# Output projection of a hybrid decoder layer: fp32 products replaced by three fp32r products of high and low parts

## The chip, the cores and the metric

One core of a Trainium2 chip runs the kernel. The metric is the device time of one execution in microseconds (us); the kernel before was run three times, and its median stands against the runs of the changed kernel. Engines are called by the profile's names: PE is TensorE's matmul side (PEld its weight loads), DVE VectorE, ACT ScalarE, POOL GpSimd, SP SyncE, which issues most DMAs.

## What is computed

The reference is a two-layer decoder trunk over 1024 tokens and 16 meta tokens, of width 1024, all in float32. Layer 0 has two head groups, whose outputs are concatenated and mapped by one output projection, which is what the change is about:

```python
def attn_recurrent_mixer(h, w_in, ..., w_out, topk):
    c_q, k_a, v_a, k_i, w_i, q_b, z_f, i_b, g_b = jnp.split(h @ w_in, splits, axis=-1)
    ...
    o_a = dsa_attention(q_a, k_a, v_a, q_i, k_i, w_i, topk)
    o_b = hgrn2_chunkwise(q_b, logf, k_b, i_b)
    o_b = rms_norm(o_b, onorm_gain) * jax.nn.silu(g_b)
    o = jnp.concatenate([o_a, o_b], axis=-1)
    return o @ w_out
...
    h = layer_norm(ALPHA * h + mix, ln_mix_g, ln_mix_b)
    h = layer_norm(ALPHA * h + swiglu(h, w_gate, w_up, w_down), ln_ffn_g, ln_ffn_b)
```

## The kernel before

The 1040 tokens are cut into nine tiles: tile 0 holds the 16 meta tokens, tiles 1 to 8 hold 128 tokens each (`TILES`, `NT` = 9). `build` runs three stages with a barrier between them.

**Stage 1, `projection`**, multiplies the input with `w_in`, scores and selects the keys. The columns of `w_in` come in twelve slabs of 256 (`SLABS`). A slab is split on chip: ACT copies it to float32r (`hi`, line 514), POOL subtracts the copy from the original (`low`, line 382), and each product is done as three float32r products (lines 498 and 501), 8 x 3 to a unit, after which ACT takes the bank out (line 538, to a scratch tensor in DRAM by a DMA of its own). A Python list `order`, written once, sets the order of work on PE, ACT and POOL: `("slab", u, k)`, `("out", u)`, `("split", j)`, `("low", j)`, and `("test", t, i)`, the rounds of a search for the three last tiles' 256th score, on ACT and DVE in turns. Slabs 2 to 5 are the columns of the recurrence's gates and queries, six units each; the units rotate over eight PSUM banks.

**Stage 2, `mixers`**, goes through steps (M, h): M = 0 to 8 is the query tile, h = 0 to 7 the head, and 14 more steps, (9, h) and (10, h), drain the pipeline. In a step PE does in this order: logits of head h (`qk`, line 1249), one level of the recurrence's gram products (lines 1282 and 1292), a job on the bank `SHARED`, transposes of the probabilities of the step before (`turn`, line 1306), products with the values of the step before that (`pv`, line 1317), and perhaps a quarter of an output projection (`quarter`, line 1242). In step 0 the job on `SHARED` comes after `turn`.

The table in `shared_job` says which job: in steps 0 to 6 of tile M these are `meta` (the meta tokens' probabilities are transposed, line 1191), `out` (the recurrence's output, lines 1211 and 1215), `kT`, `state`, `qa` (queries of the next tile), `ot_att` and `ot_rec` (transposes of the attention half and the recurrent half of tile M - 1, lines 1224 and 1220). The table in `out_job` says where a tile's four quarters of 256 output columns run. All these jobs use one PSUM bank, so each waits on `shared_done` until the job before it has been taken out, by ACT (`off_shared`) or, for a quarter, by DVE (`out_added`, line 1608, which adds it to the residual in `y`).

```python
        jobs = {0: ("meta", m - 1), 1: ("out", m - 1), 2: ("kT", m - 1), 3: ("state", m - 1), 4: ("qa", m + 1), 5: ("ot_att", m - 1),
                6: ("ot_rec", m - 1)}
...
        jobs = {7: (m - 1, 0), 1: (m - 2, 1), 3: (m - 2, 2), 5: (m - 2, 3)}
```

A quarter is 8 float32 products (one for each 128 rows of `w_out`) of the tile's transposed output `oT` with a part of the weights. The parts come in halves of 512 KB into `wq` (`load_w`, line 1007): the first half of the next quarter is asked for when PE has read the first half of this one (`wq_read`), the second when the quarter is done. Tile 7's last two quarters in the order of `LAST_ORDER` and all of tile 8's read whole quarters of 1 MB instead (`wq_last`), which lie in `kaT` and `va` and are fetched at steps (9, 0) and (9, 2), when these are no longer read (`kept_quarter`, line 1048). Tile 8's quarters have banks of their own.

On ACT step 0 is: the softmax's exponential (line 1375), `join` (two copies, line 1466, which bring the recurrence's queries together in `q_past`, once POOL has finished all levels), the copy of the turned probabilities (line 1393), the copy of the `meta` job (line 1440). On POOL the levels of the recurrence are `carry` (lines 1126 and 1130), one a step; in step 6 `begin` of the next tile comes between the carry of that step and the carry of step 7 (lines 1080 and 1097).

**Stage 3, `trunk`**, is SwiGLU, the pooling layer and the second SwiGLU. The change does not touch it.

Of the kernel before, what the change touches and what calls it, by code (L numbers as in the profile page):

```python
# [83 lines left out]
def build(nc, ins, out):  # L84
# [3 lines left out]
    with ExitStack() as top:  # L88
# [32 lines left out]
        with ExitStack() as heads:  # L121
            with ExitStack() as mixer:
# [18 lines left out]
def projection(nc, c, sem, sb, banks, ident, x, meta, w_in_v, ins, score, cqT, kaT, va, y, qz_dram, vg_dram, kiT, masks, w_qa0):  # L141
# [26 lines left out]
    slab_in_va = va[:, :, :].rearrange("p m f -> p (m f)")[:, 0:2 * SLAB].rearrange("p (s k f) -> p s k f", s=2, k=DC)  # L168

# [138 lines left out]
    def _(sp):  # L308
        for m, (t0, n) in enumerate(TILES):
# [12 lines left out]
            if m == 2:  # L322
# [8 lines left out]
                sp.dma_start(w_qi[:, :, :], ins["w_uq_idx"][0].rearrange("(k p) f -> p k f", p=P)).then_inc(w_qi_loaded, 16)  # L331
        for j, (col, _, _, _) in enumerate(SLABS):
# [5 lines left out]
            if j == len(SLABS) - 2:  # L338
                sp.wait_ge(sc_psum, len(units))
            sp.dma_start(slab_raw(j), w_in_v[:, :, col:col + SW]).then_inc(slab_loaded[j % 2], 16)  # L340
            if j == len(SLABS) - 2:
                sp.dma_start(w_qa0, ins["w_uq"][0].rearrange("(k p) f -> p k f", p=P)).then_inc(w_qa_loaded, 16)

    @block.gpsimd
    def _(pool):
# [39 lines left out]
        for what, m, *part in order:  # L385
# [121 lines left out]
    def _(act):  # L507
# [284 lines left out]
def mixers(nc, c, sem, sb, banks, ident, x, meta, ins, score, masks, w_qa0, cqT, kaT, va, y, qz_dram, vg_dram, raw, draw):  # L792
# [33 lines left out]
    u = sb(c, "u", [P, W])  # L826
    lnw = sb(c, "lnw", [P, W])
# [32 lines left out]
    op_psum, op_added = sem("op_psum"), sem("op_added")  # L860
# [102 lines left out]
    def _(sp):
# [36 lines left out]
        def load_w(job):  # L1000
            for kh in range(2):
# [27 lines left out]
        for m, h in steps:  # L1029
# [1424 lines left out]
```

## Time and profile before

| | |
|---|---|
| median of 3 runs | 2518.83 us (2517.43 to 2522.06) |
| the profiled execution | 2517.84 us, with a span of 2516.0 us |
| mean granted TensorE clock | 0.991 |
| busy: PE, PEld | 2440.6 us (97%), 2100.7 us (83%) |
| busy: DVE, ACT, POOL | 1185.0, 962.2, 1051.7 us (47, 38, 42%) |
| HBM | 215.81 MB read, 12.71 MB written |
| stage 1, stage 2, stage 3 | about 0 to 466, 466 to 932, 932 to 2516 us of the span |

The span is the time from the first to the last instruction of the profiled execution; the execution's own time holds 1.8 us more. A float32 product of 128x256 shows as two records, a float32r product as one. Records of PE overlap their successors by the time that a product needs to come out, so the length of a run of products is read from the start of its first to the start of what follows, and a wait is the number in brackets behind a row, with the engine and line that ended it. The granted clock is 1.00 at 2.4 GHz and 0.50 at 1.2 GHz.

### The profile page before, as it was taken

How to read it: one execution, taken by the hardware profiler on the slowest of the kernel's cores; microseconds unless marked ns; L12 is line 12 of the kernel's file. 1: busy time of each engine (PE TensorE's matmuls, PEld its weight loads, DVE VectorE, ACT ScalarE, POOL GpSimd, SP SyncE). 2: the span in 40 equal slices, each digit the busy share in tenths (PEclk: the TensorE clock that was granted, in tenths of full speed). 3: DMA queues.
4: the chain of work that ended last, by engine and by line, in shares of the span. 5: the costliest groups of instructions: out<-in, count | busy, mean ns of one | idle time of the engine just before them, and what ended most of it. 6: DMA issues, size and time to landing. Idle time of an engine off the chain costs nothing.

```text
span 2516.0 us, 35675 instructions
## 1 busy us (share of the span) xinstructions
PE 2440.6 (97%) x13796; PEld 2100.7 (83%) x13796; DVE 1185.0 (47%) x2304; ACT 962.2 (38%) x1630; POOL 1051.7 (42%) x584
## 2 busy tenths in 40 slices
PE   7899999989999989999999999999999999999996
PEld 7889999768888779899998888888888888888885
DVE  6788985445555423333333465323365432232224
ACT  3677783344444224222223433322333322332222
POOL 0433123365544324443443544544444444455432
PEclk9999999899999999999999999999999999999998
DMA  4101330334332334333232323233233333333331
GB/s 140 34 18 35 99 101 31 105 98 130 106 117 90 97 107 120 93 101 93 76 101 84 100 78 107 84 117 92 76 101 101 91 94 101 101 101 105 113 101 42
DMA packets 275000, 231.40 MB, mean 92 GB/s; under 512 B 10768, under 2 KB 255568, under 8 KB 274832
## 3 DMA queue, kind: packets, MB, share of 16 engines
q1 hardware_dynamic: 266640, 220.59, 29.2%
q10 hardware_dynamic: 8192, 8.52, 1.0%
q8 instruction: 111, 1.82, 0.3%
q14 instruction: 57, 0.47, 0.1%
HBM read 215.81 MB, written 12.71 MB: 91 GB/s over the span
## 4 chain that ended last, share of the span: by engine, by line
PE 60%; DMA 1%; ACT 1%; POOL 1%; DVE 1%; issue 0%; POOLq 0%; SPq 0%; ACTq 0%; DVEq 0%
PE banks L2056 38%; PE banks L2090 19%; PE banks L2122 1%; PE banks L1777 1%; DMA last_draw<-in_w_down 0%; PE banks L2081 0%; PE banks L2084 0%; POOL dL L1999 0%; PE banks L2108 0%; DMA cq_raw<-in_w_up 0%; POOL wL L1992 0%; ACT dH L2174 0%; DVE y L2314 0%; ACT hH L1787 0%; DVE n_bn L1686 0%
## 5 line engine op out<-in xcount | busy, mean ns | idle before, releaser
L1992 POOL TENSOR_TENSOR wL<-cq_raw,wH 128x2048 fp32r<-128x2048 f32 x87 | 406.6, 4673 | 528.7 <-ACT wH L2168 528.7
L2056 PE MATMUL banks<-hL,wH 128*128 128x512 f32 (+1 forms) x1760 | 618.9, 352 | 5.5 <-ACT hid L2183 2.8
L2056 PE MATMUL banks<-hH,wL 128*128 128x512 f32 (+1 forms) x1760 | 618.0, 351 | 0.0
L2056 PE MATMUL banks<-hH,wH 128*128 128x512 f32 (+1 forms) x1760 | 616.0, 350 | 0.0
L2056 PEld LDWEIGHTS banks<-hL,wH 128*128 128x128 f32 x1760 | 331.1, 188 | 54.7 <-ACT hid L2183 3.7
L2288 DVE TENSOR_TENSOR hid<-hid,banks 128x512 f32<-128x512 f32 (+1 forms) x110 | 64.3, 584 | 656.8 <-PE banks L2056 560.5
L2056 PEld LDWEIGHTS banks<-hH,wL 128*128 128x128 f32 x1760 | 331.1, 188 | 46.4
L2056 PEld LDWEIGHTS banks<-hH,wH 128*128 128x128 f32 x1760 | 331.8, 189 | 44.9
L1999 POOL TENSOR_TENSOR dL<-last_draw,dH 128x1024 fp32r<-128x1024 f32 x88 | 220.7, 2508 | 311.6 <-ACT dH L2174 311.6
L2314 DVE TENSOR_TENSOR y<-y,banks 128x512 f32<-128x512 f32 (+1 forms) x340 | 232.0, 686 | 183.4 <-PE banks L2090 182.1
L2174 ACT ACTIVATE dH<-last_draw 128x1024 fp32r<-128x1024 f32 x88 | 93.3, 1061 | 496.6 <-PE banks L2090 320.6
L2090 PE MATMUL banks<-dH,hidL 128*128 128x512 f32 x704 | 279.0, 396 | 2.3 <-issue 2.3
L2090 PE MATMUL banks<-dL,hidH 128*128 128x512 f32 x704 | 277.9, 395 | 0.0
L2090 PE MATMUL banks<-dH,hidH 128*128 128x512 f32 x704 | 277.5, 394 | 0.0
L2185 ACT ACTIVATE hidH<-hid 128x512 fp32r<-128x512 f32 (+1 forms) x110 | 60.4, 549 | 384.8 <-DVE hid L2288 384.8
L2168 ACT ACTIVATE wH<-cq_raw 128x2048 fp32r<-128x2048 f32 x87 | 166.1, 1909 | 50.3 <-DMA cq_raw<-in_w_up 41.9
L2090 PEld LDWEIGHTS banks<-dH,hidL 128*128 128x128 f32 x704 | 132.3, 188 | 34.7 <-issue 2.7
L2090 PEld LDWEIGHTS banks<-dH,hidH 128*128 128x128 f32 x704 | 132.7, 188 | 31.4
L2090 PEld LDWEIGHTS banks<-dL,hidH 128*128 128x128 f32 x704 | 132.7, 188 | 30.6
L1126 POOL TENSOR_TENSOR qp<-qp,tot 64x256 f32<-64x256 f32 x112 | 80.4, 718 | 181.1 <-PE banks L1292 176.7
L501 PE MATMUL banks<-shared,hH 128*128 128x256 f32 (+1 forms) x648 | 136.9, 280 | 0.0
L501 PE MATMUL banks<-shared,hL 128*128 128x256 f32 (+1 forms) x432 | 120.7, 280 | 0.0
(278 smaller groups left out, 4128.8 us busy)
## 6 DMA issues: line engine op xcount, KB each, us to landing
cq_raw<-in_w_gate SPq DMA_DIRECT2D x88, 512.0 KB, 4.5
cq_raw<-in_w_up SPq DMA_DIRECT2D x88, 512.0 KB, 6.0
last_draw<-in_w_down SPq DMA_DIRECT2D x88, 512.0 KB, 3.4
w_out_part<-in_w_out SPq DMA_DIRECT2D x60, 512.0 KB, 4.1
va<-in_w_in SPq DMA_DIRECT2D x10, 1024.0 KB, 5.4
va<-in_x SPq DMA_DIRECT2D x8, 512.0 KB, 4.7
vg_scratch<-y ACTq DMA_DIRECT2D x32, 128.0 KB, 1.7
y<-in_x SPq DMA_DIRECT2D x8, 512.0 KB, 8.5
```

The source lines that it names most:

```text
L501: last = nc.tensor.matmul(banks[0:n, bank, 0:SW], h[:, k, a:a + n], w[:, k, :], start=first, stop=stop)
L1126: nc.gpsimd.tensor_tensor(late, late, blocks[r, :, 0, :].to_broadcast([HD, n, 2 ** l]), ALU.mult)\
L1777: last = self.nc.tensor.transpose(self.banks[:, self.bank_of(i), k * P:k * P + n], self.y[0:n, m, kk * P:(kk + 1) * P], self.ident[0:n, 0:n])
L1992: nc.gpsimd.tensor_tensor(wL[:, ff % 2, :, :, :].rearrange("p g k f -> p (g k f)"), raw[:, :, :, :].rearrange("p g k f -> p (g k f)"), wH[ ...
L1999: nc.gpsimd.tensor_tensor(dL[:, ff % 2, :], draw, dH[:, ff % 2, :].bitcast(F32), ALU.subtract)\
L2056: last = nc.tensor.matmul(banks[:, GU + (2 * q + g) % 3, 0:n], wt[:, ff % 2, g, k, :], h[:, k, a:a + n], start=(k == 0 and part == 0), sto ...
L2090: last = nc.tensor.matmul(banks[0:n, DN + num % 3, :], h[:, (2 * g + u) % 3, t0 - ph.t0:t0 - ph.t0 + n], wt[:, u, (j % 2) * 512:(j % 2 + 1 ...
L2168: nc.scalar.activation(wH[:, ff % 2, :, :, :], raw[:, :, :, :], ACT.Copy).then_inc(w_hi, 2)
L2174: nc.scalar.activation(dH[:, ff % 2, :], draw, ACT.Copy).then_inc(d_hi, 1)
L2185: nc.scalar.activation(hidH[:, ff % 3, a - ph.t0:a - ph.t0 + n], hid[:, q % 2, 0:n], ACT.Copy)\
L2288: nc.vector.tensor_tensor(hid[:, q % 2, 0:n], hid[:, q % 2, 0:n], banks[:, GU + (2 * q + 1) % 3, 0:n], ALU.mult)\
L2314: nc.vector.tensor_tensor(at, at, banks[0:n, DN + num % 3, :], ALU.add).then_inc(y_added, 1)
```

## The change

The output projection's float32 products of tiles 0 to 7 become three float32r products each, of a low and a high part of the tile's output with a high and a low part of the weights: low x high, high x low, high x high. Four things go with that.

First, `w_out` is split in stage 1: SP loads it in eight chunks of 512 KB (`load_out`, behind slabs 5 to 8), ACT copies a chunk to its high part after the third and the fifth unit of slabs 2 to 5, POOL subtracts, and one unit later ACT sends both parts, 1 MB, to the DRAM tensor `w_out_split`. The chunks use the buffer `slab_last`, so the wait for the last score moves from slab 10 to slab 5, and slab 10 waits for the stores. Stage 2 loads halves of both parts, 1 MB each, into `wq`.

Second, the output has one buffer for each part in place of two for the whole: ACT copies a transposed half to `oH`, and DVE subtracts it to `oL` (`o_low`), which frees the bank.

Third, the tables move: `ot_att` and `ot_rec` go from steps 5 and 6 to 6 and 7, and a tile's first quarter from step 7 to step 0 of the next tile.

Fourth, only tile 8 keeps float32 products and `wq_last`, with its output in the place of `probs`; its weights are asked for at steps (9, 1) and (9, 3), after the split weights of that step. And `q_past` shares the memory of `u`, with waits that keep the two uses apart.

```diff
 def projection(...)
+    def out_part(c):
+
+        return slab_last[:, c % 2, :, :].rearrange("p k f -> p (k f)").rearrange("p (a f) -> p a f", a=2)
...
+    OUT_WITH = 5
+    first_unit = [min(i for i, u in enumerate(slab_units) if u[0] == j) for j in range(len(SLABS))]
+    split_after = [first_unit[OUT_WITH - 3 + c // 2] + 2 + c % 2 * 2 for c in range(len(OUT_CHUNKS))]
...
             order.append(("out", u))
+            if u in split_after:
+                order.append(("w_out", split_after.index(u)))
+            if u - 1 in split_after:
+                order.append(("w_out_store", split_after.index(u - 1)))
...
+        def load_out(c):
+            q, kh = OUT_CHUNKS[c]
+            if c >= 2:
+                sp.wait_ge(wo_stored[c % 2], 16 * (c // 2))
+            sp.dma_start(out_part(c)[:, 1, :].rearrange("p (k f) -> p k f", k=DC // 2),
+                         w_out_v[:, 4 * kh:4 * kh + 4, q * QW:(q + 1) * QW]).then_inc(wo_loaded[c % 2], 16)
...
             if j == len(SLABS) - 2:
-                sp.wait_ge(sc_psum, len(units))
+                for i in range(2):
+                    sp.wait_ge(wo_stored[i], 16 * len(OUT_CHUNKS) // 2)
...
+            if j == OUT_WITH:
+                sp.wait_ge(sc_psum, len(units))
+            if 0 <= j - OUT_WITH < len(OUT_CHUNKS) // 2:
+                for c in range(2 * (j - OUT_WITH), 2 * (j - OUT_WITH) + 2):
+                    load_out(c)
...
+            elif what == "w_out":
+                pool.wait_ge(wo_hi, m + 1)
+                low = out_part(m)[:, 1, :]
+                nc.gpsimd.tensor_tensor(low.bitcast(F32R), low, out_part(m)[:, 0, :], ALU.subtract).then_inc(wo_lo, 1)
...
+            if what == "w_out":
+                act.wait_ge(wo_loaded[m % 2], 16 * (m // 2 + 1))
+                nc.scalar.activation(out_part(m)[:, 0, :].bitcast(F32R), out_part(m)[:, 1, :], ACT.Copy).then_inc(wo_hi, 1)
+            if what == "w_out_store":
+                act.wait_ge(wo_lo, m + 1)
+                act.dma_start(wo_dram[OUT_CHUNKS[m]], out_part(m)).then_inc(wo_stored[m % 2], 16)
...
 def mixers(...)
+    q_past = u
...
-    q_past = sb(c, "q_past", [P, W])
-
-    oT = sb(c, "oT", [P, 2, DC, P])
-    QW = D // 4
-    wq = sb(c, "w_out_part", [P, 2, DC // 2, QW])
+
+    oH = sb(c, "oH", [P, DC, P], F32R)
+    oL = sb(c, "oL", [P, DC, P], F32R)
+    wq = sb(c, "w_out_part", [P, 2, 2, DC // 2, QW], F32R)
+    oT_last = probs[:, :, 0:DC // 2 * P].rearrange("p a (k t) -> p a k t", k=DC // 2)
...
-        jobs = {0: ("meta", m - 1), 1: ("out", m - 1), 2: ("kT", m - 1), 3: ("state", m - 1), 4: ("qa", m + 1), 5: ("ot_att", m - 1),
-                6: ("ot_rec", m - 1)}
+        jobs = {0: ("meta", m - 1), 1: ("out", m - 1), 2: ("kT", m - 1), 3: ("state", m - 1), 4: ("qa", m + 1), 6: ("ot_att", m - 1),
+                7: ("ot_rec", m - 1)}
...
-        jobs = {7: (m - 1, 0), 1: (m - 2, 1), 3: (m - 2, 2), 5: (m - 2, 3)}
+        jobs = {0: (m - 2, 0), 1: (m - 2, 1), 3: (m - 2, 2), 5: (m - 2, 3)}
...
-                sp.dma_start(wq[:, kh, :, :], w_v[:, kh * 4:kh * 4 + 4, q * QW:(q + 1) * QW]).then_inc(wq_loaded[kh], 16)
+                sp.dma_start(wq[:, kh, :, :, :].rearrange("p a k f -> p a (k f)").bitcast(F32), wo_dram[job % 4, kh]).then_inc(wq_loaded[kh], 16)
...
-            if m == NT and h in (0, 2):
-                for q in LAST_ORDER[h:h + 2]:
-                    sp.dma_start(wq_last[q], w_v[:, :, q * QW:(q + 1) * QW]).then_inc(wl_loaded[q], 16)
             if out_job(m, h):
                 t, q = out_job(m, h)
-                if t < NT - 1 and 4 * t + q + 1 < 4 * (NT - 1) - 2:
+                if 4 * t + q + 1 < 4 * (NT - 1):
                     load_w(4 * t + q + 1)
+            if m == NT and h in (1, 3):
+                for q in LAST_ORDER[h - 1:h + 1]:
+                    sp.dma_start(wq_last[q], w_v[:, :, q * QW:(q + 1) * QW]).then_inc(wl_loaded[q], 16)
...
+                for part, (o, w) in enumerate(((oL, 0), (oH, 1), (oH, 0))):
+                    last = nc.tensor.matmul(banks[0:n, bank, 0:QW], o[:, k, 0:n], wq[:, k // 4, w, k % 4, :],
+                                            start=(k == 0 and part == 0), stop=(k == DC - 1 and part == 2))
...
+                    nc.scalar.activation(oH[:, 4 * half:4 * half + 4, 0:n], o_columns(what, n), ACT.Copy).then_inc(o_hi, 1)
+                    return
...
         def join(m):
 
             act.wait_ge(carried, 3 * levels_to(m, levels_of(m)))
+            act.wait_ge(ln_done, min(m + 2, NT))
...
+        def o_low(what, m):
+            n = TILES[m][1]
+            half = what == "ot_rec"
+            dve.wait_ge(o_hi, 2 * m + half + 1)
+            at = slice(4 * half, 4 * half + 4)
+            nc.vector.tensor_tensor(oL[:, at, 0:n], o_columns(what, n), oH[:, at, 0:n].bitcast(F32), ALU.subtract)\
+              .then_inc(shared_done, 1)
```

PE around the border of two tiles, steps (3, 7) and (4, 0), before: `qa` is the tile's queries, `qp` and `qt` the recurrence's, `probs` the probabilities, `pT` those turned, `oT` the tile's output.

```order
L1306 MATMUL banks<-ident,probs 128x128 x3
L1317 MATMUL banks<-va,pT 128x64 x3
L1242 MATMUL banks<-w_out_part,oT 128x256 x8
L1249 MATMUL banks<-kaT,qaT 128x512
L1249 MATMUL banks<-kaT,qaT 128x16
L1282 MATMUL banks<-qt,key 128x128 x8
L1306 MATMUL banks<-ident,probs 128x128 x3
L1191 MATMUL banks<-ident,meta_probs 128x128
L1317 MATMUL banks<-va,pT 128x64 x3
L1249 MATMUL banks<-kaT,qaT 128x512
```

The same place in the changed kernel, from the gram products of step (3, 7) on; the last two rows are the first of eight such pairs.

```order
L1338 MATMUL banks<-qp,key 128x128 x4
L1264 MATMUL banks<-ident,on 128x128 x4
L1352 MATMUL banks<-ident,probs 128x128 x3
L1363 MATMUL banks<-va,pT 128x64 x3
L1295 MATMUL banks<-kaT,qaT 128x512
L1295 MATMUL banks<-kaT,qaT 128x16
L1328 MATMUL banks<-qt,key 128x128 x8
L1352 MATMUL banks<-ident,probs 128x128 x3
L1235 MATMUL banks<-ident,meta_probs 128x128
L1363 MATMUL banks<-va,pT 128x64 x3
L1287 MATMUL banks<-w_out_part,oL 128x256
L1287 MATMUL banks<-w_out_part,oH 128x256 x2
```

The quarter has moved from ahead of step 0's logits to behind its last products, and the transpose of `on` (`ot_rec`) has come into step 7.

SP at the end of stage 2 before, where a tensor behind the arrow is in DRAM.

```order
L1048 DMA kaT<-in_w_out 128x8x256 x2
L1048 DMA va<-in_w_out 128x8x256 x2
L1060 DMA last_draw<-in_w_down 128x1024
```

And in the changed kernel, from the halves for tile 7's quarter 1 on, which are the last two of the six in the first row.

```order
L1051 DMA w_out_part<-w_out_split 128x2048 x6
L1096 DMA kaT<-in_w_out 128x8x256 x2
L1051 DMA w_out_part<-w_out_split 128x2048 x2
L1096 DMA va<-in_w_out 128x8x256 x2
L1104 DMA last_draw<-in_w_down 128x1024
```

The last tile's weights in `kaT` stand behind the halves for tile 7's quarter 2, and the halves for its quarter 3 stand behind them.

## Rows read from the trace of the kernel before

**Rows 1.** Windows: stage 2 (PE, PEld, DVE, ACT, POOL busy; PEclk; DMA; GB/s).

```profile
466.00:932.00 466.00, 441.93 (x2865) 367.94 (x2865) 225.11 (x495) 178.91 (x460) 221.31 (x303) 0.99 0.36 112
```

**Rows 2.** Timeline (start, length, engine, line): a quarter and its successor; two evictions of stage 1.

```profile
619.90 3.62 PE L1242 MATMUL banks<-w_out_part,oT 128*128 128x256 f32 x16
623.35 1.15 PE L1249 MATMUL banks<-kaT,qaT 128*128 128x512 f32 x4
...
400.71 0.38 ACT L538 ACTIVATE y<-banks 128x256 f32<-128x256 f32 x1 [2.46 <-PE banks L501]
...
414.91 0.38 ACT L538 ACTIVATE y<-banks 128x256 f32<-128x256 f32 x1 [2.46 <-PE banks L501]
```

**Rows 3.** Windows: slabs 2 to 5 of stage 1.

```profile
225.00:325.00 100.00, 100.00 (x660) 99.41 (x659) 87.89 (x273) 77.44 (x141) 21.96 (x5) 1.00 0.29 96
```

**Rows 4.** Timeline: a copy, a subtraction, and DVE's wait at the search's end.

```profile
932.73 1.06 ACT L2204 ACTIVATE wH<-cq_raw 128x1024 fp32r<-128x1024 f32 x1 [15.90 <-PEq L101]
...
247.57 4.62 POOL L382 TENSOR_TENSOR shared<-va,shared 128x2048 fp32r<-128x2048 f32 x1 [19.08 <-ACT shared L514]
...
424.89 1.03 DVE L755 TENSOR_SCALAR_CACHE_REDUCE search_rows<-y,found 128x784 f32<-128x784 f32 x1 [19.69 <-POOL y L409]
```

**Rows 5.** Timeline of PE: first logits of step 1 at M = 2, 4, 6, 8.

```profile
526.42 0.68 PE L1249 MATMUL banks<-kaT,qaT 128*128 128x272 f32 x2
...
613.25 1.21 PE L1249 MATMUL banks<-kaT,qaT 128*128 128x512 f32 x4
...
713.05 1.53 PE L1249 MATMUL banks<-kaT,qaT 128*128 128x512 f32 x4
...
828.76 1.94 PE L1249 MATMUL banks<-kaT,qaT 128*128 128x512 f32 x4
```

**Rows 6.** Timeline of POOL: last piece of the last carry, M = 2 and 4.

```profile
525.79 0.61 POOL L1130 TENSOR_TENSOR key<-key,tot 128x256 f32<-128x256 f32 x1
...
610.93 0.61 POOL L1130 TENSOR_TENSOR key<-key,tot 128x256 f32<-128x256 f32 x1
```

**Rows 7.** Timeline of ACT: joining at M = 4, meta copies at M = 4, 6, 8.

```profile
612.83 1.26 ACT L1466 ACTIVATE q_past<-qp 64x512 f32<-64x512 f32 x2
...
614.50 0.27 ACT L1440 ACTIVATE meta_pT<-banks 128x128 f32<-128x128 f32 x1
...
714.23 0.27 ACT L1440 ACTIVATE meta_pT<-banks 128x128 f32<-128x128 f32 x1
...
830.05 0.27 ACT L1440 ACTIVATE meta_pT<-banks 128x128 f32<-128x128 f32 x1
```

**Rows 8.** Timeline of PE after two waits, and windows behind them (PEclk third from the end).

```profile
61.55 0.69 PE L452 MATMUL banks<-ident,kaT 128*128 128x128 f32 x2 [3.91 <-DVE kaT L661]
...
62.00:66.00 4.00, 4.00 (x21) 4.00 (x20) 3.48 (x4) 1.25 (x2) 4.00 (x1) 0.50 0.02 4
...
939.30 0.39 PE L2056 MATMUL banks<-hL,wH 128*128 128x264 f32 x1 [2.68 <-DVE hL L1796]
...
941.00:944.00 3.00, 3.00 (x16) 3.00 (x15) 0.00 (x0) 0.00 (x0) 0.28 (x1) 0.50 1.20 327
```

**Rows 9.** Timeline of PE: the tail of stage 2.

```profile
900.57 3.62 PE L1242 MATMUL banks<-w_out_part,oT 128*128 128x256 f32 x16
...
911.23 3.72 PE L1242 MATMUL banks<-kaT,oT 128*128 128x256 f32 x16 [1.50 <-ACT oT L1457]
915.54 0.66 PE L1220 MATMUL banks<-ident,on 128*128 128x128 f32 x4 [0.58 <-DVE y L1608]
916.88 0.48 PE L1242 MATMUL banks<-kaT,oT 128*128 128x256 f32 x1 [0.69 <-ACT oT L1453]
```

**Rows 10.** DMA issues (KB, us to landing), and the window while the tail's loads run.

```profile
va<-in_w_in SPq DMA_DIRECT2D x10, 1024.0 KB, 5.4
...
last_draw<-in_w_down SPq DMA_DIRECT2D x1, 512.0 KB, 10.0
...
900.00:906.00 6.00, 5.42 (x24) 4.14 (x23) 1.67 (x4) 0.00 (x0) 0.07 (x1) 1.00 1.10 348
```

More of the change, by code:

```diff
@@ L33 @@
 PG = D // len(POOL_WINDOWS)
+QW = D // 4
+OUT_CHUNKS = [(q, kh) for q in range(4) for kh in range(2)]
 COL_CQ, COL_KA, COL_VA = 0, Q_RANK, Q_RANK + A_WIDTH
@@ L131, in build @@
                 with stage() as c:
-                    projection(nc, c, sem, sb, banks, ident, x, meta, w_in_v, ins, score, cqT, kaT, va, y, qz_dram, vg_dram, kiT, masks, w_qa0)
+                    projection(nc, c, sem, sb, banks, ident, x, meta, w_in_v, ins, score, cqT, kaT, va, y, qz_dram, vg_dram, wo_dram, kiT, masks, w_qa0)
                 with stage() as c:
-                    mixers(nc, c, sem, sb, banks, ident, x, meta, ins, score, masks, w_qa0, cqT, kaT, va, y, qz_dram, vg_dram, raw, draw)
+                    mixers(nc, c, sem, sb, banks, ident, x, meta, ins, score, masks, w_qa0, cqT, kaT, va, y, qz_dram, vg_dram, wo_dram, raw, draw)
             hH = sb(top, "hH", [P, DC, L], F32R)
@@ L138, in build, with projection @@
             trunk(nc, c, sem, sb, banks, ident, ins, y, hH, hL, raw, draw, out)
-def projection(nc, c, sem, sb, banks, ident, x, meta, w_in_v, ins, score, cqT, kaT, va, y, qz_dram, vg_dram, kiT, masks, w_qa0):
+def projection(nc, c, sem, sb, banks, ident, x, meta, w_in_v, ins, score, cqT, kaT, va, y, qz_dram, vg_dram, wo_dram, kiT, masks, w_qa0):
     NX = 3
@@ L215, in projection @@
     dist_done, placed = sem("dist_done"), sem("placed")
+    wo_loaded, wo_stored = ([sem(f"w_out_{k}{i}") for i in range(2)] for k in ("loaded", "stored"))
+    wo_hi, wo_lo = sem("w_out_hi"), sem("w_out_lo")
     stored = [sem(f"stored{i}") for i in range(NS)]
@@ L789, in _, with mixers @@
         linked(nc.vector.tensor_scalar(masks[:, LEVELS, :], xor, 0.0, None, ALU.is_equal))
-def mixers(nc, c, sem, sb, banks, ident, x, meta, ins, score, masks, w_qa0, cqT, kaT, va, y, qz_dram, vg_dram, raw, draw):
+def mixers(nc, c, sem, sb, banks, ident, x, meta, ins, score, masks, w_qa0, cqT, kaT, va, y, qz_dram, vg_dram, wo_dram, raw, draw):
     W = 4 * P
@@ L958, in four, with o_columns @@
         return ap.rearrange("p (f t) -> p f t", f=4)
+    def o_columns(what, n):
+        return four(banks[:, SHARED, :])[:, :, P - n:P] if what == "ot_rec" else four(banks[:, SHARED, :])[:, :, 0:n]
     block = c.enter_context(nc.Block())
@@ L1233, in quarter @@
             for k in range(DC):
-                if kept_quarter(m, q):
-                    w = wq_last[q][:, k, :]
+                if m == NT - 1:
                     if k == 0:
                         pe.wait_ge(wl_loaded[q], 16)
-                else:
-                    w = wq[:, k // 4, k % 4, :]
-                    if k % 4 == 0:
-                        pe.wait_ge(wq_loaded[k // 4], 16 * (4 * m + q + 1))
-                last = nc.tensor.matmul(banks[0:n, bank, 0:QW], oT[:, m % 2, k, 0:n], w, start=(k == 0), stop=(k == DC - 1))
+                    last = nc.tensor.matmul(banks[0:n, bank, 0:QW], oT_last[:, k // 4, k % 4, :], wq_last[q][:, k, :],
+                                            start=(k == 0), stop=(k == DC - 1))
+                    continue
+                if k % 4 == 0:
+                    pe.wait_ge(wq_loaded[k // 4], 16 * (4 * m + q + 1))
+                for part, (o, w) in enumerate(((oL, 0), (oH, 1), (oH, 0))):
+                    last = nc.tensor.matmul(banks[0:n, bank, 0:QW], o[:, k, 0:n], wq[:, k // 4, w, k % 4, :],
+                                            start=(k == 0 and part == 0), stop=(k == DC - 1 and part == 2))
                 if k == DC // 2 - 1:
@@ L1404, in gates @@
                     act.wait_ge(ln_done, m)
+                if m >= 2:
+                    act.wait_ge(shared_psum, nth["out", m - 2])
                 nc.scalar.activation(ut, z, ACT.Abs).then_inc(abs_done, 1)
@@ L1451, in off_shared @@
                 ins_ = nc.scalar.activation(on[:, :], src, ACT.Copy)
-            if what == "ot_rec":
-                ins_ = nc.scalar.activation(oT[:, m % 2, 4:8, 0:n], four(src)[:, :, P - n:P], ACT.Copy)
-            if what == "ot_att":
-                if m >= 2:
-                    act.wait_ge(shared_psum, nth["op", m - 2, 3])
-                ins_ = nc.scalar.activation(oT[:, m % 2, 0:4, 0:n], four(src)[:, :, 0:n], ACT.Copy)
+            if what in ("ot_att", "ot_rec"):
+                half = what == "ot_rec"
+                if m == NT - 1:
+                    act.wait_ge(meta_kept, NU)
+                    act.wait_ge(t_psum, turned_to(NU - 1))
+                    ins_ = nc.scalar.activation(oT_last[:, half, :, :], four(src), ACT.Copy)
+                else:
+                    if m:
+                        act.wait_ge(shared_psum, nth["op", m - 1, 3])
+                    nc.scalar.activation(oH[:, 4 * half:4 * half + 4, 0:n], o_columns(what, n), ACT.Copy).then_inc(o_hi, 1)
+                    return
             ins_.then_inc(shared_done, 1)
@@ L1611, in out_added @@
                 dve.wait_ge(shared_done, nth["op", m, 3])
+        def o_low(what, m):
+            n = TILES[m][1]
+            half = what == "ot_rec"
+            dve.wait_ge(o_hi, 2 * m + half + 1)
+            at = slice(4 * half, 4 * half + 4)
+            nc.vector.tensor_tensor(oL[:, at, 0:n], o_columns(what, n), oH[:, at, 0:n].bitcast(F32), ALU.subtract)\
+              .then_inc(shared_done, 1)
         gates(0, 4)
@@ L1628, in _ @@
                 turned(i - 1)
+            if shared_job(m, h) and shared_job(m, h)[0] in ("ot_att", "ot_rec") and m < NT:
+                o_low(*shared_job(m, h))
             if out_job(m, h):
```

8 lines of the change are left out of this document (4 added, 4 removed).

## The prediction

> **What bounds the kernel now.** I read the busy time by stage first. In the second stage, where every edit of the output projection lies, TensorE is busy 441.93 of 466 us while VectorE, ScalarE and GpSimd each stand under half [rows 1]. So TensorE's own order of work sets the time there, and shorter products count in full as long as nothing makes TensorE wait. Then I read the timeline of single products. One quarter of a tile (8 fp32 products, shown as 16 records) holds TensorE from 619.90 to 623.35, 3.45 us [rows 2]. Last I looked for what is ready late where the change moves work to: the end of step 0 of each tile [rows 5 to 7], the granted clock after waits [rows 8], and the last stretch before the third stage [rows 9, 10].
>
> **The quarters themselves.** A quarter becomes 24 fp32r products of 256 columns. The first stage runs just this: a unit of 24 such products hands its bank to ScalarE every 2.84 us (400.71 to 414.91 are 5 units) [rows 2]. So a quarter saves 3.45 - 2.84 = 0.61 us. 32 quarters change (tiles 0 to 7; the last tile keeps its fp32 products): 19.5 us, of which 17.1 lie in the 28 quarters of tiles 0 to 6, on TensorE's path. The page "FP8 and Floating Point Precision" of the Trainium skill (TensorE Precision Notes) says that a true fp32 product takes four passes, so three single-pass products would take three quarters of 3.45, an estimate of 2.59 us, and the 32 quarters would save 27.5 us; no run here shows 2.59, and the sum goes by the measured 2.84.
>
> **Splitting w_out in the first stage.** Added are 8 loads, 8 ScalarE copies and 8 GpSimd subtractions of 128x1024, and 8 stores of 1 MB on ScalarE's queue. A copy of that size takes 1.06 us; a subtraction of 128x2048 takes 4.62, so half of it about 2.3 [rows 4]. TensorE is busy 100.00 of 100 us there and ScalarE 77.44 [rows 3], so the 8 copies (8.5 us, over some 90 us) just fit. What hides them: eight PSUM banks between TensorE and ScalarE's evictions, GpSimd's 19.08 us of idle time ahead of each split, and 19.69 us that VectorE waits for GpSimd at the end of its search [rows 4], which covers a search that ends later. I take 0; without that cover it is the 8.5 us of copies, and I see no gain there.
>
> **Moving the first quarter to step 0.** All jobs of these steps share one PSUM bank, and each waits until the one before it is taken out. Ahead of the moved quarter stands the turning of the meta probabilities, and ScalarE copies that out only after its softmax, the two joining copies and the copy of the turned probabilities. Before, `out` of step 1 waited for it, with two groups of products in front; now the quarter waits, with nothing behind it on TensorE to run instead. TensorE reaches that point earlier than before: the quarter has left step 7 (3.45 less) and the recurrent half's transpose has come in (about 0.5, from [rows 9]), so 2.95 us before the old start of step 1. That start was 526.42 at M = 2, 613.25 at M = 4, 713.05 at M = 6 and 828.76 at M = 8 [rows 5]. When is the copy there?
> - GpSimd's chain does not shorten, since `begin` stands between its last two levels. It ended at 526.40 and 611.54 [rows 6]. Joining, one copy and the meta copy take 612.83 to 614.77, 1.94 us [rows 7]. M = 2: 528.3 against 523.5, a wait of 4.8. M = 4: 613.5 against 610.3, 3.2.
> - From M = 6 on ScalarE's own chain from step 0's logits decides, and TensorE's path from those logits is unchanged. The copy ended at 714.50 and 830.32 [rows 7], so 1.45 and 1.56 us after the products that it now has to precede [rows 5].
> - Between these I take 4.0, 2.4 and 1.5 for M = 3, 5 and 7.
> Sum of the waits: 4.8 + 4.0 + 3.2 + 2.4 + 1.45 + 1.5 + 1.56 = 18.9. With 17.1 saved the body comes out at **+1.8 us**. The 16 subtractions for `oL` on VectorE lie beside logits and gram products, and joined queries in `u` wait only for steps long past; I take 0 for both, and a few tenths of a us each at most, since VectorE is idle half the stage [rows 1].
>
> **The clock.** After a wait of 3.91 us the granted clock was 0.50 (1.2 GHz) from 62 to 66, and after one of 2.68 us it was 0.50 from 941 to 944 [rows 8]. Half clock for 4 and 3 us costs 2 and 1.5. The waits at M = 2, 3 and 4 are longer than the second of these: 3 x 2 = **+6**, between 0 and 4 each.
>
> **The tail.** From step (9,1) on TensorE has hardly anything but quarters, and all of tile 7's now take split weights: two halves of 1 MB, where a half is asked for only when the quarter before has read it. Before, the last two quarters of tile 7 and all of tile 8 read weights that came early. A 1 MB load takes 5.4 us to land, and 348 GB/s make 3.0 us for each 1 MB behind another; loads of this queue land one behind the other (a 512 KB load took 10.0 us behind 2 MB) [rows 10]. Quarter 1 of tile 7 ended at 904.05 (900.57 + 3.48) [rows 9]; three shorter quarters and a short wait for the addition put it at about 903. Then:
> - the halves for quarter 2, asked for at 901.6 and 903, land at 907.0 and 910.0; quarter 2 ends at 911.4;
> - behind them on the queue go 2 MB for the last tile, to 916.0. The halves for quarter 3 are asked for at 908.4 and 911.4, land at 919.0 and 922.0, and quarter 3 ends at 923.4. Before it was 914.7 (911.23 + 3.45) [rows 9]: 8.7 later;
> - the attention half of tile 8 is now turned after this, not ahead of it: one more transpose and copy, 915.54 to 916.88, 1.3 us [rows 9].
> That makes **+10.0**, and the wait from 911.4 to 919.0 is twice as long as the longest that was followed by half clock here: **+2**. The third stage is unchanged and starts later by the sum.
>
> **Sum:** 1.8 + 6 + 10 + 2 = +19.8 us, about 0.8%. The profiled execution took 2517.84 us, so 2537.6; the median of the runs is 1.0 above it, so I predict **2538.6 us**.
>
> **Rivals.**
> 1. The quarters pay in full: ScalarE has the meta copy out 2.95 us before the old start of step 1, and the tail's weights are there in time. That is the point from which it decides, and [rows 6, 7] say the copy is after that start in six of seven tiles. For it: TensorE full [rows 1]. It gives 2518.8 - 19.5 = 2499. Chance 0.07.
> 2. The split weights are late in all the body, not only in the tail. Each load has doubled to 1 MB, and a half is reloaded only within the quarter. Against it: from the start of step 1 to its quarter there are 6.65 us at M = 4 (613.25 to 619.90) [rows 2, 5], and the second half, asked for when the quarter of step 0 ends, is read 1.4 us later still; a load from an idle queue takes 5.4 [rows 10]. If 24 quarters waited 1.5 us each, +36: 2575. Chance 0.06.
> 3. The waits come as forecast but the clock holds, and the halves of quarter 3 do not stand behind the last tile's 2 MB (6 us less): 1.8 + 4 = +6, 2525. For it: [rows 8] show the clock after two waits only. Against it: the 10.0 us [rows 10]. Chance 0.12.
> 4. The first stage runs over: ScalarE's added copies delay the evictions. +8.5 on top: 2547. Chance 0.05.
> The forecast as such keeps 0.70.
>
> **Numbers.** The forecast's own terms: clock 0 to 4 us at four places around the 8 taken (-8 to +8), tail loads by some 3 us either way, body by 4. So 2525 to 2553, which takes in rivals 3 and 4 and leaves out 1 and 2. A measurement of this kernel can tell about 0.2% (5 us) from no change: faster than 2513.8 only with rival 1, 0.07; within 0.2%, half of rival 3, if the waits come out shorter as well, 0.06; slower with all else, 0.70 + 0.06 + 0.06 + 0.05 = 0.87.
>
> **What would show it.** Right: a quarter takes 2.8 us from first to last start; in step 0 of M = 2 to 8 TensorE waits just ahead of the quarter, released by ScalarE's meta copy, falling from about 5 to 1.5 us; the granted clock shows 0.5 behind the first of them; in the tail a wait of some 7 us ahead of tile 7's last quarter, released by a DMA; the third stage starts some 20 us later. Wrong: no waits of TensorE at step 0 (then rival 1), or waits for weights in the middle tiles (rival 2), or the second stage starting later than before (rival 4).

## The result and the profile after

The changed kernel takes **2536.2 us** (median of 4 runs, 2535.77 to 2537.69) against 2519.26 before (4 runs): a ratio of 1.007, 95% interval 1.0058 to 1.0082, so 17 us slower. Predicted were 2538.6. The profiled execution took 2536.29 us with a span of 2534.5; it grew by 18.5, where the sum said 19.8.

Three points of the second stage split this up: the start of its first product of logits (474.49 before, 475.13 after), of its last one (886.08 and 895.51) and of the third stage's first product (932.75 and 952.02). I call the first interval the body and the second the tail. The body grew by 8.79 us, the tail by 9.84.

Windows of the second stage after (columns as in [rows 1]), then the window of slabs 2 to 5 ([rows 3]):

```profile
466.00:951.00 485.00, 435.80 (x3121) 376.79 (x3121) 234.52 (x511) 179.98 (x459) 221.85 (x303) 0.95 0.52 182
225.00:325.00 100.00, 100.00 (x662) 99.41 (x661) 84.83 (x248) 74.74 (x133) 35.52 (x12) 1.00 0.56 199
```

TensorE is busy 6.1 us less than in [rows 1], in a stage that is 19 us longer, and the mean clock fell from 0.99 to 0.95: the products did become shorter, and the time went to waits and half clock (0.50, 1.2 GHz). In slabs 2 to 5 of the first stage it still has no gap.

Timeline of PE after: the first product of the quarter in step 0, M = 2 to 8, and the logits behind it at M = 2 and 6.

```profile
530.55 0.40 PE L1287 MATMUL banks<-w_out_part,oL 128*16 128x256 f32 x1 [4.94 <-ACT meta_pT L1488]
535.57 0.62 PE L1295 MATMUL banks<-kaT,qaT 128*128 128x272 f32 x2
575.40 0.58 PE L1287 MATMUL banks<-w_out_part,oL 128*128 128x256 f32 x1 [4.18 <-ACT meta_pT L1488]
622.69 0.39 PE L1287 MATMUL banks<-w_out_part,oL 128*128 128x256 f32 x1 [2.95 <-ACT meta_pT L1488]
672.81 0.38 PE L1287 MATMUL banks<-w_out_part,oL 128*128 128x256 f32 x1 [2.26 <-ACT meta_pT L1488]
723.34 0.38 PE L1287 MATMUL banks<-w_out_part,oL 128*128 128x256 f32 x1 [1.34 <-ACT meta_pT L1488]
726.31 0.59 PE L1295 MATMUL banks<-kaT,qaT 128*128 128x512 f32 x1
777.87 0.39 PE L1287 MATMUL banks<-w_out_part,oL 128*128 128x256 f32 x1 [1.25 <-ACT meta_pT L1488]
837.49 0.39 PE L1287 MATMUL banks<-w_out_part,oL 128*128 128x256 f32 x1 [1.45 <-ACT meta_pT L1488]
```

The group of these products (busy, mean ns of one | idle before them, by releaser) sums the stage's waits:

```profile
L1287 PE MATMUL banks<-w_out_part,oL 128*128 128x256 f32 (+1 forms) x256 | 81.4, 318 | 28.5 <-ACT meta_pT L1488 18.4 <-DMA w_out_part<-w_out_split 9.9 <-ACT state_added L1497 0.2
```

18.4 us are released by ScalarE's meta copy: the seven waits above. 9.9 are released by loads of split weights, and all of these lie in the tail. At M = 6 the quarter takes 726.31 - 723.34 = 2.97 us; at M = 2 it takes 535.57 - 530.55 = 5.02, at half clock. What the copy itself waited for at M = 2 and at M = 6 stands in the timelines of POOL and ACT:

```profile
528.10 0.62 POOL L1174 TENSOR_TENSOR key<-key,tot 128x256 f32<-128x256 f32 x1
...
528.75 1.28 ACT L1520 ACTIVATE u<-qp 64x512 f32<-64x512 f32 x2 [3.44 <-POOL key L1174]
...
530.23 0.27 ACT L1488 ACTIVATE meta_pT<-banks 128x128 f32<-128x128 f32 x1
...
721.24 1.26 ACT L1520 ACTIVATE u<-qp 64x512 f32<-64x512 f32 x2
...
723.02 0.27 ACT L1488 ACTIVATE meta_pT<-banks 128x128 f32<-128x128 f32 x1
```

At M = 2 the joining (line 1520) waits 3.44 us for GpSimd's last carry, and the copy of the turned probabilities and the meta copy stand behind it; at M = 6 it waits for nothing and only takes 1.26 us of ScalarE's chain. Windows behind the first three waits, PEclk third from the end ([rows 8]):

```profile
532.00:536.00 4.00, 4.00 (x21) 2.81 (x19) 0.16 (x1) 0.00 (x0) 0.00 (x0) 0.57 0.39 106
576.00:580.00 4.00, 4.00 (x21) 4.00 (x21) 0.00 (x0) 0.72 (x2) 0.00 (x0) 0.52 0.13 25
624.00:628.00 4.00, 4.00 (x18) 3.32 (x17) 0.42 (x1) 0.02 (x1) 0.00 (x0) 0.57 0.55 203
```

The tail, timeline of PE after ([rows 9]), and the DMA issues from 895 to 945 ([rows 10]; KB each, median us to landing):

```profile
917.26 0.36 PE L1287 MATMUL banks<-w_out_part,oL 128*128 128x256 f32 x1 [2.47 <-DMA w_out_part<-w_out_split]
...
919.98 0.58 PE L1287 MATMUL banks<-w_out_part,oL 128*128 128x256 f32 x1 [0.22 <-DMA w_out_part<-w_out_split]
...
928.54 0.55 PE L1287 MATMUL banks<-w_out_part,oL 128*128 128x256 f32 x1 [6.35 <-DMA w_out_part<-w_out_split]
...
931.24 0.36 PE L1287 MATMUL banks<-w_out_part,oL 128*128 128x256 f32 x1
...
933.48 0.66 PE L1268 MATMUL banks<-ident,o_tok 128*128 128x128 f32 x4 [0.58 <-DVE y L1662]
934.82 0.66 PE L1264 MATMUL banks<-ident,on 128*128 128x128 f32 x4 [0.69 <-ACT probs L1505]
936.17 7.17 PE L1281 MATMUL banks<-kaT,probs 128*128 128x256 f32 x32 [0.69 <-ACT probs L1505]
...
952.02 2.53 PE L1841 MATMUL banks<-ident,y 16*128 16x16 f32 x24 [1.77 <-PEq L103]
```

```profile
w_out_part<-w_out_split SPq DMA_DIRECT2D x6, 1024.0 KB, 6.7
kaT<-in_w_out SPq DMA_DIRECT2D x2, 1024.0 KB, 9.0
va<-in_w_out SPq DMA_DIRECT2D x2, 1024.0 KB, 12.6
```

Tile 7's last quarter waits 6.35 us for its first half, goes on to the second at 931.24 without a wait, and TensorE moves on to tile 8 at 933.48.

### The profile page after: what moved, and what is told of

It is laid out like the page before. It is cut to its first block, busy times and chain, and to the rows that moved or that the text cites. A ratio compares the mean times of both kernels' runs of the same rounds, so it can differ in the third digit from the quotient of the medians.

```text
span 2534.5 us, 36250 instructions
## 1 busy us (share of the span) xinstructions
PE 2431.1 (96%) x14052; PEld 2106.2 (83%) x14052; DVE 1200.8 (47%) x2320; ACT 969.9 (38%) x1638; POOL 1072.2 (42%) x592
## 4 chain that ended last, share of the span: by engine, by line
PE 59%; ACT 1%; DMA 1%; POOL 1%; DVE 1%; issue 0%; POOLq 0%; SPq 0%; ACTq 0%; DVEq 0%
PE banks L2120 38%; PE banks L2154 19%; PE banks L2186 1%; DMA last_draw<-in_w_down 0%; PE banks L1841 0%; PE banks L2145 0%; PE banks L2148 0%; POOL dL L2063 0%; PE banks L2172 0%; DMA cq_raw<-in_w_up 0%; POOL wL L2056 0%; ACT dH L2238 0%; DVE y L2378 0%; ACT hH L1851 0%; DVE n_bn L1750 0%
## 5 line engine op out<-in xcount | busy, mean ns | idle before, releaser
L1421 ACT ACTIVATE probs<-probs,nmax 16x16 f32<-16x16 f32 (+8 forms) x72 | 52.9, 735 | 187.4 <-DVE nmax L1589 187.1
```

The lines of the kernel that those rows point to most:

```text
L1421: nc.scalar.activation(at, at, ACT.Exp, bias=nmax[0:n, i % 2, 2:3], scale=SLOPES[h], accum_out=sums[0:n, m % 2, h:h + 1])\
```

## The experiments

Nine kernels ran, each 5 to 11 times and against the kernel before. Body and tail are read from the same three points in each profiled execution, as differences to before (411.59 and 46.67 us).

| run | median us | ratio, 95% interval | body | tail |
|---|---|---|---|---|
| changed kernel | 2536.2 | 1.0070 (1.0058 to 1.0082) | +8.8 | +9.8 |
| e1 joining behind the meta copy | 2513.4 | 0.9985 (0.9977 to 0.9994) | -11.6 | +9.9 |
| e2 first quarter in step 7 | 2517.1 | 0.9992 (0.9983 to 1.0001) | -12.6 | +13.4 |
| e3 waits filled | 2535.3 | 1.0066 (1.0053 to 1.0078) | +4.2 | +14.3 |
| e4 last tile's loads behind | 2533.1 | 1.0057 (1.0044 to 1.0070) | +8.2 | +10.6 |
| e5 splitting alone | 2518.0 | 0.9999 (0.9990 to 1.0008) | -1.1 | +1.7 |
| e6 old tail | 2526.1 | 1.0032 (1.0021 to 1.0043) | +11.3 | -0.1 |
| e7 = e1 + e6 | 2503.2 | 0.9935 (0.9923 to 0.9948) | -12.6 | 0.0 |
| e8 = e2 + e6 | 2507.4 | 0.9956 (0.9943 to 0.9968) | -10.1 | +0.9 |
| e9 = e3 + e6 | 2527.6 | 1.0035 (1.0021 to 1.0049) | +7.5 | +0.5 |

Runs that share a body's code differ by up to 3.4 us in it (e3 and e9), so no single body says more than that. Much of this spread lies ahead of M = 2, where their code is the same: from the first logits to those of M = 2 the changed kernel took 48.2 us, e6 48.1 and e9 48.4, but e3 45.4 and e4 45.5; e2 took 48.1 and e8, with the same body, 51.5 (before: 49.7).

**e1, the joining behind the meta copy.**

```diff
-            if h == 0 and 2 <= m <= NT:
-                join(m - 1)
             if m + 1 < NT:
                 gates(m + 1, h)
...
             if shared_job(m, h) and not h:
                 off_shared(*shared_job(m, h))
+            if h == 0 and 2 <= m <= NT:
+                join(m - 1)
```

> The changed kernel, with ScalarE's two joining copies (join) put behind the copy of the meta job in step 0; nothing else moves. Theory (the quarter of step 0 waits for ScalarE's meta copy, and at M = 2 to 4 that copy is late because the joining ahead of it waits for GpSimd's last carry): the waits ahead of the quarter, 4.94, 4.18, 2.95, 2.26, 1.34, 1.25, 1.45 us in the changed kernel, fall to 1.5 or less at M = 2, 3 and 4 and lose up to 1 us at the others; the clock no longer falls there (5 us more); 12 to 17 us less than the changed kernel, so about 2521. Rival A (softmax and turned probabilities alone set the copy's time): the waits stay within 1 us of what they were, time within 3 us of 2536. Rival B (the wait only moves on): `out` of step 1 now waits for the joining, with 2 us or more at M = 2 to 4, and the time falls by 6 us at most.

The timelines of ACT and PE in this run, at M = 2 and at M = 4:

```profile
526.91 0.27 ACT L1488 ACTIVATE meta_pT<-banks 128x128 f32<-128x128 f32 x1
527.79 1.29 ACT L1520 ACTIVATE u<-qp 64x512 f32<-64x512 f32 x2 [0.61 <-POOL key L1174]
...
527.23 0.29 PE L1287 MATMUL banks<-w_out_part,oL 128*16 128x256 f32 x1 [0.26 <-ACT meta_pT L1488]
...
609.77 0.38 PE L1287 MATMUL banks<-w_out_part,oL 128*128 128x256 f32 x1
```

The waits are gone, not only shortened: 0.26 us at M = 2, 0.30 at M = 3, and from M = 4 on the trace shows none. `out` of step 1 does not wait for the joining, which now runs beside the quarter. The body is 20.3 us shorter than in the changed kernel, more than the theory's 12 to 17: the waits from M = 5 on, 6.3 us together, vanished whole, where up to 1 us each was expected. Rivals A and B fall. The tail is as long as in the changed kernel.

**e2, the first quarter back in step 7.**

```diff
-        jobs = {0: (m - 2, 0), 1: (m - 2, 1), 3: (m - 2, 2), 5: (m - 2, 3)}
+        jobs = {7: (m - 1, 0), 1: (m - 2, 1), 3: (m - 2, 2), 5: (m - 2, 3)}
```

> The changed kernel, with each tile's first quarter back in step 7 (the two transposes stay in steps 6 and 7, the quarter at the end of step 7 behind the transpose of the recurrent half). Theory (the body's loss is the waits of step 0): no wait for the meta copy is left; in its place the quarter waits in step 7 for ScalarE's and VectorE's taking out of the transpose, about 1.5 us at the small tiles and less at the large ones, where more turned probabilities and value products stand between; no clock fall; body 10 to 17 us shorter, so 2519 to 2526. Rival (the body's loss lies elsewhere, in late weights or in the quarters themselves): the body ends within 4 us of the changed kernel's, 2532 to 2540. Rival (the wait is only moved): the waits of step 7 sum to 15 us or more, and the time stays above 2530.

Three of the seven quarters of step 7 (M = 2 to 4), timeline of PE in this run:

```profile
558.75 0.39 PE L1287 MATMUL banks<-w_out_part,oL 128*128 128x256 f32 x1 [1.13 <-DVE oL L1672]
...
601.90 0.39 PE L1287 MATMUL banks<-w_out_part,oL 128*128 128x256 f32 x1 [1.04 <-DVE oL L1672]
...
648.53 0.39 PE L1287 MATMUL banks<-w_out_part,oL 128*128 128x256 f32 x1 [0.76 <-DVE oL L1672]
```

The wait is now for VectorE's `oL`; the seven sum to 4.2 us. The 17.1 us that the prediction put on the 28 quarters, less these 4.2, is 12.9; the body came out 12.6 shorter. But e8, with the same body, came out only 10.1 shorter, so this agreement does not fix what a quarter saves; that is read further down. What e2 shows is that the loss in the body was the place of the first quarter. The time fell below the 2519 of the theory, though the tail, at half clock from 896 to 908, took 13.4 us back.

**e3, the waits filled** with products whose results nobody reads.

```diff
+        FILL = {2: 5, 3: 4, 4: 3}
...
             if out_job(m, h):
                 t, q = out_job(m, h)
                 if t < NT - 1:
+                    if h == 0 and m in FILL:
+                        stream(FILL[m])
                     on_shared("op", t, q)
```

> The changed kernel, with 5, 4 and 3 products whose results nobody reads put ahead of the quarter of step 0 at M = 2, 3 and 4, so that TensorE works through most of its wait. Theory (the waits of over 2.9 us let the granted clock fall, and each fall costs about 2, 2 and 1 us behind the wait): the quarter starts when it did, the granted clock stays at 1.00 behind it, and the time falls by 4 to 6 us, to about 2531. Rival (the fall of the clock hides behind later waits, so it costs nothing): clock at 1.00, time within 1.5 us of 2536. Rival (the added products themselves delay the quarter): time 2537 or more.

The granted clock stayed at 1.00 behind M = 2, 3 and 4, and the body was 4.6 us shorter than in the changed kernel. But 2.8 of these lie ahead of M = 2 and so ahead of the added products, and the clock now fell behind the waits of M = 5 and M = 8, where it had held in the changed kernel; windows of this run:

```profile
664.00:668.00 4.00, 3.23 (x15) 3.23 (x16) 0.00 (x0) 2.06 (x4) 0.00 (x0) 0.58 0.00 0
832.00:836.00 4.00, 4.00 (x19) 3.73 (x19) 0.38 (x1) 0.19 (x2) 0.00 (x0) 0.59 0.46 170
```

The quarters there took 4.41 and 4.48 us against 2.97 and 2.98. So of the 5.1 us that the three places had cost, the body got back some 1.8. The tail was 4.5 longer, with 11.9 us of waits for weights in place of 9.9 and tile 8's four quarters 1.7 longer at a lower clock, and the time did not move. The theory's time is wrong, the rival's right, though by another way than the rival said. Why the tail lost more in this run stays open.

**e4, the last tile's 4 MB behind the last split halves.**

```diff
-            if m == NT and h in (1, 3):
-                for q in LAST_ORDER[h - 1:h + 1]:
+            if m == NT and h == 3:
+                for q in LAST_ORDER:
```

> The changed kernel, with the last tile's 4 MB of weights all asked for behind the split halves of tile 7's last quarter. Theory (the 6.35 us wait ahead of tile 7's last quarter is the 2 MB for the last tile that stand ahead of its halves on the queue): that wait falls to 1 to 3 us (a 1 MB load by itself still takes 5 to 6), the last tile's quarters find their weights or wait 1 us at most, and the third stage starts 4 to 6 us earlier: about 2531. Rival (the tail is bound by bytes, 10 MB from 905 to 932): the wait comes back ahead of the last tile's quarters, released by a DMA, and the time stays within 1.5 us of 2536.

Timeline of PE in this run: both halves of tile 7's quarter 2, the second half of its quarter 3, tile 8; and two windows.

```profile
914.29 0.36 PE L1287 MATMUL banks<-w_out_part,oL 128*128 128x256 f32 x1 [3.42 <-DMA w_out_part<-w_out_split]
...
918.22 0.58 PE L1287 MATMUL banks<-w_out_part,oL 128*128 128x256 f32 x1 [1.99 <-DMA w_out_part<-w_out_split]
...
926.15 0.58 PE L1287 MATMUL banks<-w_out_part,oL 128*128 128x256 f32 x1 [1.49 <-DMA w_out_part<-w_out_split]
...
932.35 8.86 PE L1281 MATMUL banks<-kaT,probs 128*128 128x256 f32 x32 [0.69 <-ACT probs L1505]
```

```profile
916.00:920.00 4.00, 2.01 (x10) 1.78 (x9) 0.00 (x0) 0.00 (x0) 0.00 (x0) 0.50 0.84 305
924.00:928.00 4.00, 2.51 (x12) 2.21 (x11) 0.41 (x1) 0.00 (x0) 0.00 (x0) 0.50 1.02 377
```

The 6.35 us wait is gone, and nothing waits for tile 8's weights; still the tail is not shorter. TensorE now runs at half clock from 916 to 928: the quarters themselves take longer, and the first two float32 quarters of tile 8 took 8.86 us where they had taken 7.17. Neither theory nor rival holds: the queue's order sets where TensorE waits, not when the tail ends.

**e5, the splitting alone**: the kernel before with the first stage of the changed one.

```diff
             order.append(("out", u))
+            if u in split_after:
+                order.append(("w_out", split_after.index(u)))
+            if u - 1 in split_after:
+                order.append(("w_out_store", split_after.index(u - 1)))
...
```

> The kernel before, with only the splitting of w_out added in the first stage; the second stage is the old one and does not read the split weights. Theory (the eight banks, GpSimd's idle time and VectorE's wait hide it): the first logits of the second stage start within 1.5 us of 474.49 and the time stays within 2 us of the kernel before. Rival (ScalarE's added copies delay the evictions): up to 8.5 us more.

No cost: the first logits at 474.67, the ratio 0.9999.

**e6, the old tail.** Tile 7's last two quarters are float32 products again, of a copy of its output in the place of `w_qa`, which is free by then.

```diff
+    oT_kept = w_qa[:, :, :].rearrange("p k f -> p (k f)")[:, 0:DC * P].rearrange("p (k t) -> p k t", k=DC)
...
+    def kept_quarter(t, q):
+
+        return t == NT - 1 or (t == NT - 2 and q in LAST_ORDER[0:2])
...
+            if m == NT and h in (0, 2):
+                for q in LAST_ORDER[h:h + 2]:
+                    sp.dma_start(wq_last[q], w_v[:, :, q * QW:(q + 1) * QW]).then_inc(wl_loaded[q], 16)
...
+                    if m == NT - 2:
+                        act.wait_ge(shared_psum, nth["qa", NT - 1])
+                        nc.scalar.activation(oT_kept[:, 4 * half:4 * half + 4, :], o_columns(what, n), ACT.Copy)
```

> The changed kernel, with the tail of the kernel before: tile 7's last two quarters are float32 products again, of a float32 copy of its output kept beside the two parts, with the weights in kaT and va, which are asked for at (9, 0) and (9, 2). Theory (the tail's loss is tile 7's quarters waiting for split halves that can be asked for only when the quarter before is done, and the half clock that follows): no wait of over 1.5 us for weights is left after tile 7's second quarter, the clock stays at 1.00 there, and the tail, which had grown by 9.8 us, grows by 0 to 2: time 2526 to 2528. Rival (the body's delay of 9.4 us is what moves the tail, and the loads would be late anyway, since kaT's 2 MB now stand ahead of the halves of the second quarter): waits of 3 us or more ahead of that quarter, time above 2531.

Timeline of PE in this run, from tile 7's third quarter on:

```profile
915.28 3.72 PE L1288 MATMUL banks<-kaT,w_qa 128*128 128x256 f32 x16 [0.58 <-DVE y L1672]
919.59 3.72 PE L1288 MATMUL banks<-kaT,w_qa 128*128 128x256 f32 x16 [0.58 <-DVE y L1672]
...
926.58 7.17 PE L1288 MATMUL banks<-kaT,probs 128*128 128x256 f32 x32 [0.69 <-ACT probs L1512]
...
942.43 4.12 PE L1851 MATMUL banks<-ident,y 16*128 16x16 f32 x24 [1.78 <-PEq L103]
```

No wait for weights is left, and the tail is as long as before to 0.1 us, with the clock at 1.00 up to 940. The slower product with its weights there beats the faster one that waits for them.

**e7 and e8, both places mended.** The edits of e1 and e6, and of e2 and e6, together.

> The edit of the late joining and the old tail together. Theory (two separate places): the gains add, 2513 less 8 to 10, so 2503 to 2506, a ratio to the kernel before of 0.994 to 0.995, faster than both kernels. Rival (the shorter body makes the tail's loads later against TensorE, so the tail gives it back): 2510 or more.

> The first quarter in step 7 and the old tail together. Theory: body as in the run with step 7 alone (12.6 us shorter than before from the first to the last logits), tail as before within 2 us: 2518 - 12.6 + 0 to 2, so 2505 to 2508. Rival (the tail's loss, 13.4 us in the run with step 7 alone, is not that of the weights): 2512 or more.

Both times came out as expected. e7, at 2503.2 us, is 0.65% faster than the kernel before and the fastest of all: body 12.6 us shorter, tail unchanged, and 886.08 - 872.63 = 13.45 us earlier at the last logits is also what the third stage gained (932.75 - 919.30).

**e9, the waits filled with the old tail.**

> The run with the old tail (2526.1 us), with the products that nobody reads put ahead of the quarter of step 0 at M = 2, 3 and 4 once more. Theory (filling the three long waits saves the half clock behind them, 4 to 5 us in the body, and only the tail's own waits and half clock took that back where the fill stood alone): with no waits in the tail the gain reaches the end, 2521 to 2523, and the third stage starts that much earlier. Rival (the clock that is kept at M = 2 to 4 is lost again later in the body or in the third stage, whatever the tail does): 2525 to 2527.

The theory fails again: 2527.6 against 2526.1 for e6, with intervals that overlap almost wholly. In the profiled executions the body was 3.8 us shorter than in e6, but the third stage took 1585.9 us (span 2527.5 less 941.61) against 1581.9, with a wait of 2.5 us for ScalarE (1.1 in e6) and a lower clock near 1014. That is one execution, 1.7 us above the median of its kernel; in the other profiled executions the third stage took 1581.9 to 1583.3 us.

## Why the prediction was right, and where not

**The quarters: right in kind, the size too large.** From step 1 to step 2 and from step 3 to step 4 of M = 6 the difference to the kernel before shrinks by 0.64 and 0.58 us, against the 0.61 forecast. The estimate of 2.59 us per quarter, worked out from the four passes of a true fp32 product that the Trainium skill's "FP8 and Floating Point Precision" (TensorE Precision Notes) states, would have shown 0.86 there; these rows are nearer to 2.84. Over whole tiles less is left. From step 1 of M = 6 to step 1 of M = 8 lie eight quarters, and e1 has no wait ahead of any of them; timeline of PE in e1:

```profile
708.74 1.48 PE L1295 MATMUL banks<-kaT,qaT 128*128 128x512 f32 x4
...
820.25 1.88 PE L1295 MATMUL banks<-kaT,qaT 128*128 128x512 f32 x4
```

That is 111.51 us, where [rows 5] have 828.76 - 713.05 = 115.71: 4.20 us for eight quarters, 0.53 each. The changed kernel gives the same 0.53 (840.47 - 726.31 = 114.16, less the waits of 1.25 and 1.45). The first quarter saves least: in its new place it makes step 0 of M = 7 3.12 us longer in e1, and in step 7 it had taken 3.51 before. So the term of the 28 quarters is an estimated 28 x 0.53 = 14.8 us, not 17.1. e2's 12.6 came near to 17.1 - 4.2 by luck: 14.8 - 4.2 = 10.6 lies between its body and the 10.1 of e8.

**The splitting: right**, by e5.

**The waits of step 0: right, one by one.** Forecast 4.8, 4.0, 3.2, 2.4, 1.45, 1.5, 1.56 (18.9); measured 4.94, 4.18, 2.95, 2.26, 1.34, 1.25, 1.45 (18.4). e1 shows the mechanism by its removal. One thing was read too narrowly: from M = 6 on the prediction called ScalarE's own chain the bound, which holds, but the joining was part of that chain, and e1 shows that all seven waits hung on the order of two jobs.

**The clock in the body: the size fits, the rule does not.** It fell behind M = 2, 3 and 4, as forecast. The three quarters there took 5.02, 4.91 and 4.11 us against 2.97 at M = 6, so 5.1 us together, where the forecast had 6. But the prediction chose these places because their waits were longer than one that had been followed by half clock, and in e4 and e6, with the same seven waits, the clock held behind M = 4 (2.94 and 2.96 us) and fell behind waits of 1.34 and 1.45 us. What the half clock costs in the end stays open: e3 and e9 kept the clock up in three places, with bodies 4.6 and 3.8 us shorter than without the filling, and the whole time was the same.

**The body's sum** was 1.8 + 6 = 7.8, and it grew by 8.8. The terms as measured give 18.4 + 5.1 - 14.8 = 8.7. This is closer than the single body allows: 1.7 us were lost in M = 1, ahead of any quarter (its logits of steps 0 and 4 start at 489.86 and 508.77, before at 489.31 and 506.49), and about as much was gained elsewhere, within the spread of 3.4.

**The tail: the path right, the clock's 2 us not.** The forecast was 10 us and 2 more for the clock, and 9.84 was measured. Put on the old axis (9.43 us back), tile 7's last quarter starts at 919.1, where the prediction had 919.0, and ends at 923.5 (933.48 less the wait of 0.58), where it had 923.4; the added turn of tile 8 costs 934.82 - 933.48 = 1.34. The step that failed is the clock's 2 us on top. The clock was low, but only the quarter's first half ran slowly (928.54 to 931.24, 2.70 us, where half of 2.84 is 1.42), and its second half then found its weights there without a wait. Two halves land some 3.0 us apart by the prediction's own estimate from [rows 10], so a faster first half would have waited for the second; that is argued, and no run separates it. And the reason given for the 8.7 us, the last tile's 2 MB on the queue, is not the cause by itself, as e4 shows. What e6 shows is that weights which can be asked for only when the quarter before has read its own make the tail long, and weights fetched ahead do not.

**The whole sum** was -17.1 + 18.9 + 6 + 12 = 19.8; as measured it is -14.8 + 18.4 + 5.1 + 9.8 = 18.5. That it came so near is in part luck: the quarters saved 2.3 us less than forecast, and the tail cost 2.2 us less.

**The rivals.** Late weights in all the body (2575) and a first stage that runs over (2547) did not come about, nor did a clock that holds together with halves that come early (2525): the clock fell in three places, and the last quarter's halves came 6.35 us late. Payment in full, which the prediction gave for weights in time and a meta copy in time, is what e7, with 30 of the 32 quarters changed, comes near to: 2503 against its 2499.

## What to carry to other kernels

When a job is moved behind another on a shared bank, look at what the engine that frees the bank does before it: here two copies that nobody needed yet stood ahead of the one that all waited for, and putting them behind it was worth 20 us of body, more than the faster products themselves. A faster product whose operand has twice the bytes paid here only where the operand was fetched ahead; at the end of the stage, the old and slower product with its weights at hand was 10 us better. And a wait that is removed by reordering a queue may come back as a lower clock, so compare where the next stage starts, not the wait.

## What the runs showed of the hardware

The granted clock behind a wait of the same length is not the same in every execution. In e5, whose second stage is that of the kernel before, the wait of 1.50 us in the tail ([rows 9] has the same) was followed by a lower clock, timeline and windows of this run:

```profile
910.28 5.41 PE L1286 MATMUL banks<-kaT,oT 128*128 128x256 f32 x16 [1.50 <-ACT oT L1501]
```

```profile
908.00:912.00 4.00, 2.38 (x8) 1.87 (x9) 2.31 (x5) 0.90 (x3) 0.33 (x1) 0.80 0.04 17
912.00:916.00 4.00, 3.69 (x13) 2.69 (x11) 0.20 (x1) 0.00 (x0) 0.00 (x0) 0.78 0.00 0
```

The 16 records took 5.41 us there and 3.72 in [rows 9], where the clock was 1.00: 1.7 us for the same products in the same place, and e5's tail is 1.7 us longer. The same shows in the body: behind the wait of M = 6 (1.34 us) the quarter took 2.97 us in the changed kernel and 4.48 in e4 and e6.
